# Every second weight unit from unit 75 on issued by GpSimd on its own queue

### What is the reference?

```python
h = rms_norm(x, ln_mix_g)
proj = h @ w_in                      # q | k | v | pooling channels | gate logits, 6144 columns
q, k, v, u, gate_logits = jnp.split(proj, splits, axis=-1)
o = diff_attention(q, k, v, rel_bias_table, lam)
o = rms_norm(o, subln_g, SUBLN_EPS) * (1.0 - lambda_init)
y_attn = o.reshape(B, S, ATTN_WIDTH) @ w_proj_attn
y_pool = multiscale_pool(u, w_pool_grp, pool_scale) @ w_proj_pool
g_attn, g_pool = jnp.split(jax.nn.sigmoid(gate_logits), 2, axis=-1)
x = x + (g_attn * y_attn + g_pool * y_pool) @ w_out
h = rms_norm(x, ln_mlp_g)
x = x + jnp.square(jax.nn.relu(h @ w_mlp_up)) @ w_mlp_down
return rms_norm(x, ln_final_g)
```

### What was edited?

From unit 75 on, the odd units are loaded by GpSimd (its instruction stream gets the loads after its memsets), each buffer with a second semaphore for loads that come from GpSimd; the even units, x_own and fin_bc stay with SyncE. Each load keeps its buffer and the event that it waits for, and ScalarE waits for the semaphore of the queue that brings the unit. Arithmetic and the order of PLAN are the same.

```diff
--- before.py
+++ after.py
@@ -148,6 +148,7 @@
 NEAR_AHEAD = (17, 28, 33, 38, 40, 41, 44, 49)
 OWN_AHEAD = 84
 FINAL_AHEAD = 126
+SOFT_FROM = 75
 X_AHEAD = (2, 2, 4, 4, 4, 4, 4, 4)
 
 
@@ -470,6 +471,7 @@
         row_copied = sem("row_copied")
         k_ready = sem("k_ready")
         w_landed = [sem(f"w_landed{i}") for i in range(len(raw_slots))]
+        w_soft = [sem(f"w_soft{i}") for i in range(len(raw_slots))]
         w_hi_ready = sem("w_hi_ready")
         w_lo_ready = sem("w_lo_ready")
         unit_done = sem("unit_done")
@@ -570,6 +572,19 @@
             width = heads.stop - heads.start
             return lin_bank(item)[:, 0:width * P].rearrange("p (h n) -> p h n", h=width)
 
+        def on_pool(u):
+            return u >= SOFT_FROM and u % 2 == 1
+
+        def load_unit(eng, u):
+            slot, _, by, _ = RAW[u]
+            wait_through(eng, by)
+            eng.dma_start(raw_unit(u), weights[u]).then_inc((w_soft if on_pool(u) else w_landed)[slot], 16)
+
+        def wait_landed(eng, u):
+            slot = RAW[u][0]
+            uses = sum(RAW[v][0] == slot and on_pool(v) == on_pool(u) for v in range(u + 1))
+            eng.wait_ge((w_soft if on_pool(u) else w_landed)[slot], 16 * uses)
+
         def turned(w, part, k):
 
             return {"map": z_t, "pp": map_t, "pa": o_t, "out": m_t, "up": h2_t}[w][:, part, k] \
@@ -618,11 +633,6 @@
 
         @block.sync
         def _(sp):
-            def load_unit(u):
-                slot, _, by, _ = RAW[u]
-                wait_through(sp, by)
-                sp.dma_start(raw_unit(u), weights[u]).then_inc(w_landed[slot], 16)
-
             def load_x(t):
 
                 sp.dma_start(x_tok[:, t], x_blocks[t]).then_inc(x_in[t], 16)
@@ -664,8 +674,10 @@
                 for t in range(TB):
                     if X_AHEAD[t] == u:
                         load_x(t)
+                if u and on_pool(u):
+                    continue
                 if u:
-                    load_unit(u)
+                    load_unit(sp, u)
                 else:
                     sp.dma_start(x_raw[:, 0, 0:HALF], x_chunks[0][:, 0:HALF]).then_inc(first_in[0], 16)
                     sp.dma_start(raw_unit(0)[:, 0:HALF], weights[0][:, 0:HALF]).then_inc(first_in[1], 16)
@@ -692,12 +704,14 @@
             pool.wait_ge(bias_stored, 32)
             for i in range(2):
                 pool.memset(bias[0:CHUNK, i * S + CHUNK:i * S + P], NEG).then_inc(masks_set, 1)
+            for u in range(N_UNITS):
+                if on_pool(u):
+                    load_unit(pool, u)
 
         @block.scalar
         def _(act):
             def split_hi(u):
-                slot, _, _, use = RAW[u]
-                act.wait_ge(w_landed[slot], 16 * use)
+                wait_landed(act, u)
                 wait_through(act, HI[u][2])
                 c = slice(0 if u else HALF, UNIT)
                 act.activation(unit(u, 0)[:, c], raw_unit(u)[:, c], ACT.Copy).then_inc(w_hi_ready, 1)
```

### Where does the old version spend its time?

The page is one execution under the profiler, slowest core; times in us unless marked ns, Lnnn a source line. Parts: engine busy times, 40 slices in busy tenths (PEclk is TensorE's granted clock), DMA queues, the critical chain, the costliest instruction groups (busy, mean ns, idle before and its releaser), DMA issues.

```text
span 421.5 us, 6232 instructions; the slowest of 8 cores (418.9 to 421.5 us)
## 1 busy us (share of the span) xinstructions
PE 401.8 (95%) x2416; PEld 351.7 (83%) x2416; DVE 301.0 (71%) x417; ACT 254.6 (60%) x369; POOL 3.0 (1%) x11
## 2 busy tenths in 40 slices
PE   3999999999999999999999999999978999999994
PEld 2878888978989897989989889998977788888883
DVE  2568898997868445444367356799986889796983
ACT  3575772883727323333245364899656899696862
POOL 1000001000000000000000000000000000000000
PEclk9999999999999999999999999999999999999998
DMA  6999865890808011101306821699999999999941
GB/s 174 324 336 336 260 201 149 260 292 15 248 10 236 25 52 62 62 0 51 112 0 203 257 102 50 189 288 318 344 323 337 307 329 346 331 308 266 339 169 50
DMA packets 25869, 84.96 MB, mean 202 GB/s; under 512 B 3408, under 2 KB 5072, under 8 KB 25840
## 3 DMA queue, kind: packets, MB, share of 16 engines
q1 hardware_dynamic: 25568, 84.45, 63.6%
q0 software_dynamic: 128, 0.10, 0.2%
q10 hardware_dynamic: 144, 0.01, 0.0%
HBM read 83.98 MB, written 0.57 MB: 201 GB/s over the span
## 4 chain that ended last, share of the span: by engine, by line
PE 76%; DMA 8%; DVE 6%; ACT 5%; issue 2%; SPq 2%; ACTq 0%; DVEq 0%
PE lin_ps L1184 21%; PE lin_ps L1173 11%; PE s_ps L1290 9%; PE lin_ps L1210 8%; DMA x_own<-in_x 5%; PE s_ps L1267 5%; PE lin_ps L1267 4%; DMA x_tok<-in_x 3%; PE s_ps L1114 3%; PE s_ps L1231 3%; DVE w_lo L850 3%; PE tp_ps L1254 2%; PE lin_ps L1114 2%; ACT w_hi L703 1%; PE s_ps L1080 1%
## 5 line engine op out<-in xcount | busy, mean ns | idle before, releaser
L850 DVE TENSOR_TENSOR w_lo<-w_raw,w_hi 128x1024 fp32r<-128x1024 f32 (+1 forms) x74 | 87.6, 1214 | 26.7 <-ACT w_hi L703 26.4
L703 ACT ACTIVATE w_hi<-w_raw 128x1024 fp32r<-128x1024 f32 (+1 forms) x74 | 75.1, 1050 | 14.8 <-PE lin_ps L1184 6.7
L1184 PE MATMUL lin_ps<-h_lo,w_hi 128*128 128x512 f32 x128 | 50.9, 398 | 0.0
L1184 PE MATMUL lin_ps<-h_hi,w_lo 128*128 128x512 f32 x128 | 50.0, 390 | 0.0
L1184 PE MATMUL lin_ps<-h_hi,w_hi 128*128 128x512 f32 x128 | 49.9, 390 | 0.0
L1173 PE MATMUL lin_ps<-w_lo,h_hi 128*128 128x256 f32 x128 | 37.0, 289 | 0.0
L1173 PE MATMUL lin_ps<-w_hi,h_hi 128*128 128x256 f32 x128 | 36.2, 283 | 0.0
L1173 PE MATMUL lin_ps<-w_hi,h_lo 128*128 128x256 f32 x128 | 36.2, 283 | 0.0
L765 ACT ACTIVATE k_hi<-k_raw 128x512 fp32r<-128x512 f32 x16 | 10.1, 630 | 39.9 <-DVE k_raw L945 39.9
L1184 PEld LDWEIGHTS lin_ps<-h_lo,w_hi 128*128 128x128 f32 x128 | 24.0, 188 | 6.9 <-issue 1.4
L1184 PEld LDWEIGHTS lin_ps<-h_hi,w_lo 128*128 128x128 f32 x128 | 24.0, 188 | 5.1
(11 more groups left out here) (329 smaller groups left out, 1021.2 us busy)
## 6 DMA issues: line engine op xcount, KB each, us to landing
w_raw<-in_weights SPq DMA_DIRECT2D x78, 512.0 KB, 6.5
w_raw_val<-in_weights SPq DMA_DIRECT2D x16, 512.0 KB, 18.5
w_raw_map<-in_weights SPq DMA_DIRECT2D x13, 512.0 KB, 19.0
w_raw_own<-in_weights SPq DMA_DIRECT2D x9, 512.0 KB, 19.3
x_tok<-in_x SPq DMA_DIRECT2D x8, 512.0 KB, 18.6
x_raw<-in_x_t SPq DMA_DIRECT2D x7, 512.0 KB, 13.7
w_raw_end<-in_weights SPq DMA_DIRECT2D x6, 512.0 KB, 19.0
scale_bc<-in_weights SPq DMA_DIRECT2D x3, 512.0 KB, 18.8
```

Of the source, the lines that this page charges most:

```text
L703: act.activation(unit(u, 0)[:, c], raw_unit(u)[:, c], ACT.Copy).then_inc(w_hi_ready, 1)
L850: dve.tensor_tensor(unit(u, 1)[:, c], raw_unit(u)[:, c], f32(unit(u, 0))[:, c], ALU.subtract).then_inc(w_lo_ready, 1)
L1184: ins = pe.matmul(lin_bank(item), unit(units[0], w)[:, cols(k, P)], h_t[x][:, k, cols(half, HALF)], start=(k, w, x) == (0, 0, 1), stop=(k, ...
```

### What were the times without the change?

| | |
|---|---|
| time, median of 3 runs | 423.9 us (423.67 to 470.99) |
| the profiled execution's own time | 423.25 us |
| its span, slowest core | 421.5 us (cores 418.9 to 421.5) |
| granted TensorE clock of the cores | 0.994 to 0.999 |
| busy: PE, DVE, ACT, POOL | 95%, 71%, 60%, 1% |
| weight queue (q1), share of 16 DMA engines | 63.6%, 84.45 MB |

### What was expected?

The prediction took the full DMA weight queue up to x_own, then TensorE, as bounds. x_own 4.8 us later, less perhaps 1 us, gave 423.9 + 4 = 428 us, range 421 to 438.

### Faster or slower?

The edit cost 2.9% of the run time.

The changed kernel takes 436.68 us (4 runs, 434.64 to 437.79) against 423.78 us: a ratio of 1.0293, 95% interval 1.0268 to 1.0317, so slower by 12.9 us. The ratio leaves out one execution of the kernel before, of 470.99 us: such a slower state shows in some executions of most kernels here. The profiled execution took 437.06 us; its cores span 427.9 to 435.3 us, where before they spanned 418.9 to 421.5 us.

The account below looks back on a forecast made before the run.

Parts of the forecast that it names:

- What bounds the kernel there: From about 270 us: DMA engines full, x_own behind some 13 units, landing 20.49 us after issue; TensorE full afterwards.
- The shares: From unit 75's issue, near 288 us: SyncE's and GpSimd's queues might share the DMA engines evenly.
- how much GpSimd's queue would be given before x_own lands: Before x_own lands: three to four more units go ahead of it, 3 x 1.59 = 4.8 us later.
- a queue that never runs dry: While x_own waits, SyncE's 14 transfers go at half rate; x_own near 331 us, about 437 us; slower by over 2% 0.30.
- A term that brought nothing: At x_own's issue: SyncE no longer waits for unit 83's buffer first, saving perhaps 1 us.
- The end of the queue moves less: At the end of the weight transfers, near 405 us: it moves less than x_own, since total bytes are the same.
- The rival of 420 us: At x_own: GpSimd's small share lets x_own overtake up to five units, TensorE's idle 4.3 us go; no chance of its own.
- Fewer bytes per us as a second cause: From 290 to 405 us: a mixed queue moving 8% fewer bytes per us would cost 9 less 4 us.

### Why was the prediction wrong in size and right in mechanism?

The main cause: **GpSimd's queue gets every second packet of the DMA engines, and what is in it is needed later than what waits in SyncE's queue. Odd weight units pass older transfers; x_own, the core's block of x that the residual add needs, stands in SyncE's queue and lands on core 2 at 329.3 us instead of 314.5.** On the eight cores the eviction that needs it begins 6.0 to 14.8 us later, and the spans grow by the same to within 1.7 us. When GpSimd's loads were tied to the landing of the even unit three places ahead, with both queues kept, the kernel took 1.0059 of the time before instead of 1.0293; tied to the unit eleven places ahead, 1.0122.

- *What bounds the kernel there.* The prediction said that the DMA engines are full from 270 us on, that x_own waits behind a backlog of some 13 transfers, and that TensorE is full behind it to the end. All three held: the engines' share is 0.88 from 270 to 280 us and 1.00 after that. From the eviction that needs x_own to the last one, core 2 took 98.5 us before (314.58 to 413.08) and 100.1 us after (329.41 to 429.48): a late x_own is paid in full.
- *The shares.* It said that the two queues might share evenly. They do, on core 2: 462 packets to 466, 550 to 548, 534 to 535 in three stretches from 295 to 329.4 us.
- *The step that failed: how much GpSimd's queue would be given before x_own lands.* The prediction took units 75 to 83, which were ahead of x_own in any case, and then 85, 87, 89 and perhaps 91: three to four units more than in one queue, priced at 4.8 us. There were seven, 85 to 97. The timeline of GpSimd on core 2 shows their issue from 298.60 to 316.10 us, one every 2.9 us on average, as TensorE works through the merge and frees buffers. At half rate the queue takes 3.2 us for a unit (0.524 MB at half of 327 GB/s), so it is supplied faster than it is served and doesn't run dry. The delay isn't needed for that supply: on each core the seventh load is issued at 313.5 to 316.2 us, about when x_own landed in the kernel before. Seven units of 1.6 us are 11.2 us; the eviction that needs x_own begins 10.9 us later in the median of the cores, and x_own lands 12.2 us later on the slowest core of the one run than on that of the other. The forecast named this case, a queue that never runs dry, as the way to about 437 us (measured 436.7), but gave slower by over 2% only 0.30. That was the wrong order of the two cases. The nearness of its 437 is in part luck: it wrote x_own's landing as 331 us, where its own 288 + 45 is 333.
- *A term that brought nothing.* The prediction took off 1 us because SyncE would issue x_own earlier. It did on seven of eight cores, by up to 4.2 us (296.6 to 292.4 us on core 7), and x_own still landed later on all eight.
- *Proof that it is the later units.* With only units 75, 77, 79, 81 and 83 on GpSimd, which were ahead of x_own in any case, the kernel took 1.0042 of the time before. With only 85, 87 and on there, and all that precedes x_own issued as before, it took 1.0290.
- *"The end of the queue moves less."* That held: the weights end near 406 us on the slowest core both before and after (an estimate from the bytes: 0.60 MB left at 404 us before, 0.75 MB after, at 330 GB/s). But the prediction saw one victim, x_own, and took the weight units behind it to be safe. In the changed kernel no wait for a weight unit shows in core 2's chain behind x_own; that this is because TensorE starts the MLP late there is argued, not tested alone. With x_own issued by GpSimd instead, it landed near 311 us and the kernel still took 1.0256: an even unit of the last MLP stages now took 31.8 us to land on core 0, against 20.6 us before, and ScalarE waited 4.9 us for it. With the change made only from unit 103 on, after x_own, it took 1.0305 (435.56 us, or 1.027, in the one execution in which no core ran at a lower clock), with TensorE busy 11.6 of the 20 us from 360 to 380 on core 0. So the costs don't add up, they stand in for one another: whichever even transfer is needed first pays.
- *The rival of 420 us.* It had x_own overtake the other loads, and an idle stretch of 4.3 us of TensorE go away. The reading behind it was too large: in the kernel before, VectorE waited only 2.2 us for x_own on the slowest core. And when x_own came 5 us earlier on core 0 (311.5 instead of 316.4 us, issued by GpSimd), its eviction began at 317.40, where before it began at 316.54, since the splits ahead of it on VectorE (of weights into high and low parts) then waited for an even unit that took 28.3 us to land.
- *Fewer bytes per us as a second cause.* Not what happened. From 286 us until x_own landed, the kernel before moved 10.29 MB in 31.2 us (330 GB/s on core 7); the changed one moved 14.22 MB in 43.4 us (328 GB/s on core 2). The difference in bytes, 3.93 MB or 7.5 units, takes 12.0 us at this rate and is the delay.
- *The rest.* On core 2 the span grew by 1.6 us more than x_own was late. TensorE stood still from 317.2 to 330.2 us, and the granted clock, 1.00 before, was 0.50 from 325 to 335 us and 0.89 from 335 to 340, as these rows of the stretches of core 2 show:

```profile
320.00:325.00 5.00, 0.00 (x0) 0.00 (x0) 0.00 (x0) 0.00 (x0) 0.00 (x0) 0.74 0.99 322
325.00:330.00 5.00, 0.00 (x0) 0.00 (x0) 0.59 (x2) 0.07 (x1) 0.00 (x0) 0.50 1.01 292
330.00:335.00 5.00, 4.78 (x23) 4.78 (x24) 3.35 (x7) 4.76 (x11) 0.54 (x1) 0.50 1.01 366
335.00:340.00 5.00, 5.00 (x30) 4.58 (x30) 3.24 (x5) 1.93 (x6) 0.53 (x1) 0.89 1.03 324
```

  0.50 is the level of 1.2 GHz. That the lower clock makes up the 1.6 us is borne out by the eight cores. Take for each core TensorE's busy time from 315 to 340 us times the share of the clock that was missing: it is 1.4 to 1.7 us on cores 3, 4 and 6, where the part behind the eviction grew by 0.3 us at most, and 2.9 to 3.1 us on cores 1, 2 and 7, where it grew by 1.5 to 1.7 us; cores 0 and 5 lie between in both. No run tests it alone.
- *What stays open.* Tied to the unit three places ahead, the kernel is still 0.6% slower, though x_own there lands at 315.1 us or earlier on every core, no later than before; on its slowest core the part behind x_own takes 101.3 us instead of 98.5, with ScalarE waiting up to 2.9 us at a time for weight units. Whether a closer coupling would take that away wasn't tried.

### What carries over to other kernels?

A queue whose transfers wait behind one another is also a schedule. Where the DMA engines were already full, the second queue added no bytes per us (328 GB/s for 330); it gave half of them to whatever was in it, and a transfer of the first queue took 1.7 times as long (34.5 us for 20.5). Before splitting a queue, list what is waiting in the first one when the second begins, ask which of it is needed first, and count what the second can be fed until then: compare how often the engines free a buffer (here every 2.9 us) with what one transfer takes at half rate (here 3.2 us). If two queues are wanted, let the issue in one follow the landing in the other, so that the order of use is nearly kept (here 1.0059 for 1.0293).

### What did the runs show of the hardware that was not expected?

The two queues share packet by packet almost exactly (1549 of GpSimd's to 1546 of SyncE's between 295 and 329.4 us on core 2), with no preference for the work issued first.

GpSimd's queue starts late: on all eight cores of the changed kernel no packet of it moves in the first 4 us after its first load is issued, and the first ones move between 4 and 5 us after it, with the DMA engines full of SyncE's transfers (on core 2 issued at 286.99 us, no packet before 291).

SyncE's queue takes only so much. In the kernel before, where x_own is issued with some 12 transfers ahead of it (6.93 MB moved until it landed, 13.2 units with itself), the issue holds SyncE for 3.2 to 4.4 us on the eight cores; in the changed kernel, with some ten ahead of it on core 2 (5.62 MB, 10.7 units with itself), for 0.6 to 3.1 us. A load of SyncE's near 276 us took 0.33 us. GpSimd's loads held it for 0.53 to 0.56 us each, but with only four or five outstanding (an estimate: 12 issued by 316.1 us, 4.06 MB or 7.7 units moved by then), so these runs don't show whether its queue has such a limit.
